# A hybrid attention and Mamba-2 trunk on eight cores: the chunked scan of the prompt with one exponent per weight, its decay sums passed through DRAM as three bf16 parts

## The edit

For the prompt's scan the exponent is taken of `cs_l + (ln dt_s - cs_s)`: the row part comes to PSUM by two bf16 products per 512 columns (a mask of -1e30 and the rows of `cs` as three bf16 parts), and the column part is ScalarE's bias, so an activation covers one head (128 columns). The rows get their layout by a store to DRAM and a load. dt, the sums and their exponents move ahead of, and into, the convolution. The gate of `xdt` falls away, the masked copy of C·B too; all four products with C·B are VectorE's; GpSimd keeps the state's decay, `xD` and the gate `z`. The result of the norm is written to `zs` in bf16, transposed in bf16, and scaled on the way to `hT` by VectorE. All square roots become Ln and Exp, and ScalarE's tables are loaded by hand at stage boundaries. The samples' scan keeps its old form, but for its norm.

```diff
-                e.activation(s[:, 1:2], s[:, 0:1], AF.Sqrt, bias=EPS, scale=1.0 / D).then_inc(*n_rt.inc((u, blocks[n])))
+                e.activation(s[:, 1:2], s[:, 0:1], AF.Ln, bias=EPS, scale=1.0 / D).then_inc(*n_rt.inc((u, blocks[n], "ln")))
+                e.wait_ge(*n_rt.at((u, blocks[n], "ln")))
+                e.activation(s[:, 2:3], s[:, 1:2], AF.Exp, scale=-0.5).then_inc(*n_rt.inc((u, blocks[n])))
...
         norm_act(e, u, range(nb), rows, m["norm"])
+        e.preload_act_table_set(SILU)
...
+        r, wv = R_OF[(u, 12)], wview((u, 12))
+        e.wait_ge(*w_loaded(r))
+        for b in range(NB):
+            for kt in range(8):
+                m = e.matmul(PS[5][:, b * 32:(b + 1) * 32], hT[:, kt, b * 128:(b + 1) * 128], wv[:, kt, :], start=kt == 0, stop=kt == 7)
+        m.then_inc(*dt_mm.inc((u, NB - 1)))
...
+            if step == 5:
+                prep_pe(e, u)
...
-            scan_pe(e, u, 128, len(blocks_of(u)), sc_p, tri, ugt, ones, BcT, CT)
+            pscan_pe(e, u)
...
+        e.wait_ge(*dt_add.at(u))
+        e.activation(dts[:], dts[:], AF.Exp).then_inc(*dt_exp.inc(u))
+        e.wait_ge(*dt_exp.at(u))
+        e.activation(dts[:], dts[:], AF.Ln, bias=1.0).then_inc(*dt_ln.inc(u))
+        if gi >= G0 - 1:
+            e.wait_ge(*dt_ln.at(u))
+            e.activation(lndt[:], dts[:], AF.Ln, bias=1e-30).then_inc(*dt_ln.inc((u, "ln")))
+        e.preload_act_table_set(SILU)
...
+            if step == 6:
+                prep_act(e, u)
+        e.preload_act_table_set(LNEXP)
...
+            if step == 8:
+                prep_dve(e, u)
...
+            if gi >= G0 - 1 and c == 7:
+                nb = len(blocks_of(u))
+                e.wait_ge(*p_cs.at(u))
+                e.dma_start(out=csd[0:3 * nb].rearrange("(p b) h l -> h p b l", p=3),
+                            in_=cs3[:, :, 0:nb * 128].rearrange("h p (b l) -> h p b l", b=nb)).then_inc(*cs_st.dma(u))
+            if gi >= G0 - 1 and c == 8:
+                nb = len(blocks_of(u))
+                e.wait_ge(*cs_st.at(u))
+                e.dma_start(out=csr[0:3 * nb, :], in_=csd[0:3 * nb].rearrange("b h l -> b (h l)")).then_inc(*cs_ld.dma(u))
...
+    def prep_pe(e, u):
+        e.wait_ge(*p_a.at(u))
+        if u[1] >= G0 - 1:
+            for i, b in enumerate(blocks_of(u)):
+                for w, lhs in enumerate((tri, ugt, ones)):
+                    e.matmul(PS[6][:, i * 96 + w * 32:i * 96 + (w + 1) * 32], lhs[:], sa[:, b, :], start=True, stop=True)
+            for i, b in enumerate(blocks_of(u)):
+                x = e.matmul(PS[7][0:32, i * 128:(i + 1) * 128], sa[:, b, :], tri[:], start=True, stop=True)
+            if u != US3:
+                x.then_inc(*p_mm.inc(u))
...
+    def prep_act(e, u):
+        e.preload_act_table_set(LNEXP)
+        e.wait_ge(*p_mm.at(u))
+        if u[1] < G0:
+            e.activation(sdec[:].rearrange("p b h -> p (b h)"), PS[6][:, 96:96 + (NB + 1) * 32], AF.Exp).then_inc(*p_act.inc((u, "state")))
+        if u[1] >= G0 - 1:
+            nb = len(blocks_of(u))
+            e.activation(dec3[:, 0:nb, :].rearrange("p b h -> p (b h)"), PS[6][:, 0:nb * 96], AF.Exp).then_inc(*p_act.inc(u))
+        e.preload_act_table_set(SILU)
...
+            e.tensor_copy(hi, PS[7][0:32, 0:nb * 128]).then_inc(*p_cs.inc((u, 0)))
+            e.wait_ge(*p_cs.at((u, 0)))
+            e.tensor_tensor(cs, PS[7][0:32, 0:nb * 128], hi, ALU.subtract).then_inc(*p_cs.inc((u, 1)))
+            e.wait_ge(*p_cs.at((u, 1)))
+            e.tensor_copy(mid, cs).then_inc(*p_cs.inc((u, 2)))
+            e.wait_ge(*p_cs.at((u, 2)))
+            e.tensor_tensor(cs, cs, mid, ALU.subtract).then_inc(*p_cs.inc((u, 3)))
+            e.wait_ge(*p_cs.at((u, 3)))
+            e.tensor_copy(lo, cs).then_inc(*p_cs.inc(u))
+            e.wait_ge(*dt_ln.at((u, "ln")))
+            e.tensor_tensor(vb[:, 0:nb, :], lndt[:, b0:b0 + nb, :], PS[6][:, 0:nb * 96].rearrange("p (b w) -> p b w", b=nb)[:, :, 0:32], ALU.subtract
+                            ).then_inc(*p_v.inc(u))
+            e.wait_ge(*p_act.at(u))
+            e.tensor_tensor(dte[:, 0:nb, :], dec3[:, 0:nb, 32:64], dts[:, b0:b0 + nb, :], ALU.mult).then_inc(*p_dte.inc(u))
+            e.memset(ssq[:], 0.0).then_inc(*p_dte.inc((u, "zero")))
+
...
+                for gg in range(4):
+                    if k:
+                        e.wait_ge(*d_e.at((u, k - 1, gg)))
+                    p = PS[gg][:, 0:512]
+                    e.matmul(p.rearrange("p (h l) -> p h l", h=4), ident_bf[:], negm[:].unsqueeze(1).to_broadcast([128, 4, 128]), start=True, stop=False)
+                    sel = bsel[:, k // 2:k // 2 + 1] if nb == NB else ones_bf[0:3, 0:1]
+                    e.matmul(p, sel.to_broadcast([3 * nb, 128]), csr[0:3 * nb, (h0 + 4 * gg) * 128:(h0 + 4 * gg + 4) * 128],
+                             start=False, stop=True).then_inc(*d_mm.inc((u, k, gg)))
...
+                for gg in range(4):
+                    e.wait_ge(*d_mm.at((u, k, gg)))
+                    if k:
+                        e.wait_ge(*w_dve.at((u, k - 1, gg)))
+                    for hl in range(4):
+                        h = 16 * (k % 2) + 4 * gg + hl
+                        x = e.activation(Es[gg][:, hl * 128:(hl + 1) * 128], PS[gg][:, hl * 128:(hl + 1) * 128], AF.Exp,
+                                         bias=vb[:, k // 2, h:h + 1])
+                    x.then_inc(*d_e.inc((u, k, gg)))
...
+                r = sq[:, 8 + q0:12 + q0]
+                e.activation(r, sq[:, q0:q0 + 4], AF.Ln, bias=EPS).then_inc(*y_rt.inc((u, k, "ln")))
+                e.wait_ge(*y_rt.at((u, k, "ln")))
+                e.activation(r, r, AF.Exp, scale=-0.5).then_inc(*y_rt.inc((u, k)))
+                e.wait_ge(*y_rt.at((u, k)))
+                for gg in range(4):
+                    e.activation(zs[:, chunk_of(u, k), c0 + gg * 256:c0 + (gg + 1) * 256], yb[:, gg * 256:(gg + 1) * 256], AF.Identity,
+                                 scale=sq[:, 8 + q0 + gg:9 + q0 + gg]).then_inc(*y_n.inc((u, k, gg)))
...
+    def pscan_dve(e, u):
+        n = 2 * len(blocks_of(u))
+        for step in range(n + 4):
+            k = step
+            if k < n:
+                p = PS[pscan_bank(u, "cb", k, 0)]
+                for gg in range(4):
+                    e.wait_ge(*d_e.at((u, k, gg)))
+                    if gg == 0:
+                        e.wait_ge(*cb_mm.at((u, k)))
+                        if k >= 2:
+                            e.wait_ge(*yd_mm.at((u, k - 2, 1)))
+                    e.tensor_tensor(WTs[k % 2][:, 4 * gg:4 * gg + 4, :], Es[gg][:].rearrange("p (h l) -> p h l", h=4),
+                                    p[:, gg * 128:(gg + 1) * 128].unsqueeze(1).to_broadcast([128, 4, 128]), ALU.mult).then_inc(*w_dve.inc((u, k, gg)))
+            k = step - 1
+            if 0 <= k < n:
+                i, h0, yb = k // 2, 16 * (k % 2), ybs[k % 2]
+                if k >= 2:
+                    e.wait_ge(*y_n.at((u, k - 2, 3)))
+                for bk in range(2):
+                    e.wait_ge(*yo_mm.at((u, k, bk)))
+                    e.tensor_tensor(yb[:, bk * 512:(bk + 1) * 512].rearrange("p (h d) -> p h d", h=8),
+                                    PS[pscan_bank(u, "yo", k, bk)][:, 0:512].rearrange("p (h d) -> p h d", h=8),
+                                    dec3[:, i, h0 + bk * 8:h0 + bk * 8 + 8].unsqueeze(2).to_broadcast([128, 8, HD]), ALU.mult).then_inc(*yo_t.inc((u, k, bk)))
+                for bk in range(2):
+                    hv = hst[:, h0 + bk * 8:h0 + bk * 8 + 8, :]
+                    e.wait_ge(*st_cd.at((u, k, bk)))
+                    e.wait_ge(*st_mm.at((u, k, bk)))
+                    e.tensor_tensor(hv, hv, PS[pscan_bank(u, "st", k, bk)][:, 0:512].rearrange("p (h d) -> p h d", h=8), ALU.add
+                                    ).then_inc(*st_ad.inc((u, k, bk)))
+                for bk in range(2):
+                    v = yb[:, bk * 512:(bk + 1) * 512]
+                    e.wait_ge(*yo_t.at((u, k, bk)))
+                    e.wait_ge(*yd_mm.at((u, k, bk)))
...
+                e.tensor_tensor(xw[:], xv, dte[:, k // 2, h0:h0 + 16].unsqueeze(2).to_broadcast([128, 16, HD]), ALU.mult).then_inc(*xw_d.inc((u, k)))
+            k = step - 3
+            if 0 <= k < n:
+                k0 = 8 * (k % 2)
+                e.wait_ge(*y_tr.at((u, k)))
+                e.tensor_tensor(hT[:, k0:k0 + 8, cb_of(u, k)], PSB[pscan_bank(u, "tr", k, 0)][:, 0:1024].rearrange("p (a q) -> p a q", a=8),
+                                nwT[:, k0:k0 + 8].unsqueeze(2).to_broadcast([128, 8, 128]), ALU.mult).then_inc(*yp_out.inc((u, k)))
...
+            k = step
+            if k < n:
+                i, h0 = k // 2, 16 * (k % 2)
+                for bk in range(2):
+                    hv = hst[:, h0 + bk * 8:h0 + bk * 8 + 8, :]
+                    if k >= 2:
+                        e.wait_ge(*st_bf.at((u, k - 2, bk)))
+                    elif u == US3:
+                        e.wait_ge(*ps_act.at("bf"))
```

(130 more changed lines are left out.)

166 lines of the change are left out of this document (107 added, 59 removed).

## The program it belongs to

```python
    cs = jnp.cumsum(dtc * A, axis=2)
    causal = (jnp.arange(T)[:, None] >= jnp.arange(T)[None, :])[:, :, None, None]
    seg = cs[:, :, :, None] - cs[:, :, None]
    lmat = jnp.exp(jnp.where(causal, seg, -jnp.inf))
    cb = jnp.einsum('bclgn,bcsgn->bclsg', Cc, Bc)
    w = cb[..., None] * lmat * dtc[:, :, None]
    y_diag = jnp.einsum('bclsgr,bcsgrp->bclgrp', w, xc)
    decay = jnp.exp(cs[:, :, -1:] - cs)
    states = jnp.einsum('bcsgn,bcsgr,bcsgrp->bcgrpn', Bc, decay * dtc, xc)
    ...
    y_off = jnp.einsum('bclgn,bcgrpn,bclgr->bclgrp', Cc, h_prev, jnp.exp(cs))
    y = (y_diag + y_off).reshape(b, L, SSM_GROUPS, SSM_REP, SSM_HEAD_DIM)
```

## The kernel as it stood

| | |
|---|---|
| time, median of three runs | 5252.77 us (5215.62 to 5425.56) |
| profiled execution: its time / span of its slowest core | 5211.15 us / 5209.6 us |
| busy: PE, VectorE, ScalarE, GpSimd | 3678.3, 2983.1, 2258.6, 1808.9 us |
| scan of group 7, 4400 to 4540 us, busy: PE, VectorE, ScalarE, GpSimd | 55.06, 78.35, 67.30, 75.64 of 140 us |
| granted TensorE clock there / in the convolution ahead of it (4170 to 4362 us) | 0.67 / 0.92 |
| ScalarE table loads, 1.283 us each: at the norm of the scan, ahead of its exponents, at the norms of the sub-layers | 30, 24, 22 |

### Its profile

The page is one execution under the profiler, slowest core; times in us unless marked ns, Lnnn a source line. Parts: engine busy times, 40 slices in busy tenths (PEclk is TensorE's granted clock), DMA queues, the critical chain, the costliest instruction groups (busy, mean ns, idle before and its releaser), DMA issues.

```text
span 5209.6 us, 71395 instructions; the slowest of 8 cores (5170.0 to 5209.6 us)
## 1 busy us (share of the span) xinstructions
PE 3678.3 (71%) x19960; PEld 1949.5 (37%) x19960; DVE 2983.1 (57%) x4520; ACT 2258.6 (43%) x5603; POOL 1808.9 (35%) x1309
## 2 busy tenths in 40 slices
PE   3877877968862588459797467887377885385665
PEld 2333434434331344334343433444333443342433
DVE  1755764674571275736466646558554748463374
ACT  2533633544441354445354444444453634552333
POOL 0331430431352043535044533135531225541162
PEclk9887887978985699779799678898788898696656
DMA  7792321321547433006332014132024231036595
GB/s 162 136 204 98 106 102 62 121 98 64 148 126 146 138 118 106 25 33 170 98 134 98 1 57 158 66 125 82 1 89 142 92 118 50 1 130 153 194 301 186
DMA packets 187875, 577.61 MB, mean 111 GB/s; under 512 B 36096, under 2 KB 115233, under 8 KB 132705
## 3 DMA queue, kind: packets, MB, share of 16 engines
q1 hardware_dynamic: 130450, 514.25, 29.3%
q0 software_dynamic: 57040, 58.79, 8.2%
HBM read 542.72 MB, written 93.13 MB: 122 GB/s over the span
## 4 chain that ended last, share of the span: by engine, by line
PE 39%; DVE 16%; issue 16%; ACT 11%; DMA 10%; POOL 6%; SPq 1%; DVEq 0%; ACTq 0%; POOLq 0%
PE psb L554 13%; PE psb L877 8%; PE psb L702 5%; DVE st L1101 4%; DVE ft L936 2%; PE psb L1002 2%; DMA ring<-w_up 2%; PE psb L1292 2%; DVE hT L517 2%; ACT PT L802 2%; DMA ring<-w_dn 2%; POOL xD L1559 1%; DMA ring<-wscr 1%; PE psb L490 1%; PE psb L1024 1%
## 5 line engine op out<-in xcount | busy, mean ns | idle before, releaser
L877 PE MATMUL psb<-hT,ring 128*128 128x512 bf16 (+1 forms) x4928 | 960.6, 359 | 57.2 <-DVE hT L517 20.8
L929 DVE SCALAR_TENSOR_TENSOR ft<-U,fcw,ft 128x512 f32<-128x512 f32 (+1 forms) x616 | 641.1, 1041 | 65.9 <-DVE ft L936 2.3
L877 PEld LDWEIGHTS psb<-hT,ring 128*128 128x128 bf16 x4928 | 449.5, 102 | 565.8 <-issue 73.5
L1101 DVE SCALAR_TENSOR_TENSOR st<-U,scw,st 128x512 f32<-128x512 f32 x696 | 552.1, 846 | 182.5 <-POOL st L1128 181.1
L954 POOL TENSOR_SCALAR ft<-U,fcw 128x512 f32<-128x512 f32 (+1 forms) x308 | 384.4, 1251 | 700.7 <-ACT U L913 694.4
L554 PE MATMUL psb<-ring,actb 128*128 128x512 bf16 (+1 forms) x2200 | 516.8, 400 | 85.3 <-ACT U L913 62.3
L1128 POOL TENSOR_SCALAR st<-U,scw 128x512 f32<-128x512 f32 x232 | 351.0, 1513 | 611.1 <-ACT U L1070 608.0
L507 ACT ACTIVATE sqn<-xg 128x1024 bf16<-128x1024 f32 (+1 forms) x117 | 123.3, 1054 | 938.6 <-DVE small L534 747.6
L566 DVE TENSOR_TENSOR xg<-xg,psb 128x512 f32<-128x512 f32 (+1 forms) x202 | 126.5, 681 | 663.5 <-PE psb L554 663.4
L947 POOL TENSOR_TENSOR actb<-actb,ft 128x512 bf16<-128x512 bf16 (+1 forms) x308 | 391.6, 1273 | 260.6 <-DVE ft L929 252.5
L936 DVE SCALAR_TENSOR_TENSOR ft<-U,fcw,ft 128x512 f32<-128x512 f32 (+1 forms) x616 | 430.9, 700 | 81.1 <-POOL ft L954 59.2
(11 more groups left out here) (274 smaller groups left out, 6209.9 us busy)
## 6 DMA issues: line engine op xcount, KB each, us to landing
ring<-wscr SPq DMA_DIRECT2D x341, 1024.0 KB, 4.8
wscr<-ring SPq DMA_DIRECT2D x53, 1024.0 KB, 9.5
ring<-w_up POOLq DMA_DIRECT2D x22, 1024.0 KB, 27.0
xg<-xp SPq DMA_DIRECT2D x32, 512.0 KB, 8.9
h0n<-sssm SPq DMA_DIRECT2D x16, 1024.0 KB, 10.6
o_sssm<-hnew SPq DMA_DIRECT2D x16, 1024.0 KB, 7.2
ring<-w_in POOLq DMA_DIRECT2D x12, 1024.0 KB, 21.8
ring<-w_dn POOLq DMA_DIRECT2D x10, 1024.0 KB, 22.1
```

The lines of the kernel that those rows point to most:

```text
L877: x = e.matmul(PS[j % 4][:, 0:Tn], wv[:, kt, q * 128:(q + 1) * 128], hT[:, kt, 0:Tn], start=kt == 0, stop=kt == 7)
L929: e.scalar_tensor_tensor(t[:], u_tile(m, j)[:, 0:Tn], wj[:, 0:1], t[:], op0=ALU.mult, op1=ALU.add).then_inc(*u_t0.inc((u, j)))
L1101: e.scalar_tensor_tensor(t[:], U3[j % 5][:, k:k + T], wj[:, k:k + 1], t[:], op0=ALU.mult, op1=ALU.add).then_inc(*x_t[k].inc((u, j)))
```

## On the chip

The edit saved 9.3% of the run time.

The changed kernel takes 4763.82 us (median) against 5264.19 us before. The ratio is 0.9074, with a 95% interval of 0.8988 to 0.9159.

A forecast was written before the change was run, and what follows sets the result against it. No engine is full; a closed chain through GpSimd, the state and ScalarE sets the scan's pace. Savings of 347, 80 and 20 us less 50 give near -395 off about 5235: 4845 us expected, between 4750 and 4950.

The forecast's parts named there:

- the links: Scan step before: chain from which the change takes table loads, GpSimd's `xdt` and C·B products, TensorE's fp32 products, VectorE's `rhsA`.
- The step was put at 12.5 us: Scan, half a chunk: 22.7 us falls to 12.5, with VectorE some 11, ScalarE about 10.5; 34 steps save 347 us.
- Preparation outside the scan: Dt and decay leave the scan's start: 10 to 15 us per five scans, 8 per history state, about 80 us.
- The price in the convolution: Ahead of the scan: three-part split, its products and dt cost 10 us per SSD stage, 50 us in all.
- The sum: Whole kernel: all savings less the convolution's cost, near -395 us, off about 5235 us.
- The norms: Norms without table loads, together with the hop to VectorE, give perhaps 20 us.
- The way in which it might have been slower: Weights' queue, waiting for sums through DRAM, delays five scans 40 us each; steps save only 88 us: about 5350 us.

## Review

### Why the prediction was right

**Where the 443 us come from.** The profiled executions took 5209.6 us before and 4766.8 after, on the core slowest in both. From VectorE's last product of the convolution to the output projection, groups 4 to 6 lose 104 us each and group 7 loses 106 (199.8 to 93.6 us), 419 in all. Of group 7's share, 83 us are the seven steps between the first and the last state update (152.5 to 69.4), 14 us the way in, up to the first update (26.1 to 12.3), and 9 us the way out, from the last one (21.2 to 11.8). Up to the next norm, group 3 with its one scanned chunk loses 36 us there, and the three pure history groups 18 us each, 53 in all. The convolution ahead takes some of it back: 6 us in each of groups 4 to 7, 11 in group 3 and 7 to 9 in each history group, 59 us together. That makes 449 us, and some 6 are lost elsewhere in these mixers; all other sub-layers together are as long as before, within 1 us.

**The main cause** is that a step of the scan went from 21.8 us in the mean to 9.9 in group 7 (a step is half a chunk, 16 heads, from one state update to the next). The old step was a closed chain through four engines, as the chain of waits before shows:

```profile
4442.03 2.34 POOL xdt L1558
4444.38 2.84 POOL xD L1559
4447.22 2.01 POOL hst L1568 x2
...
4449.39 0.70 DVE hst L1488
...
4451.48 2.02 PE psb L1292 x16
...
4457.86 1.28 ACT L1402
...
4461.46 1.28 ACT L1379
```

GpSimd makes `xdt` (the tokens times dt), `xD` (the tokens times D) and the state's decay one after the other; VectorE's state update, ScalarE's exponent, 2.5 us of TensorE's fp32 products and transposes, ScalarE's copies and norm and its two table loads follow. No engine was busy for more than 58% of the seven steps. The runs price three parts. With Ln and Exp and hand-loaded tables alone, the old kernel's step fell by 2.7 us in the middle of a scan and by 2.2 in the mean, and its time to 0.9859 (0.9826 to 0.9891); with the two loads put back into the new scan, its step rose by 2.5 us. Without `xdt` the old step fell by 1.5 us in the mean, of the product's 2.35, since a second chain, through VectorE's `xw` (the tokens times decay and dt) and TensorE's fp32 products, lay close behind; with `xdt` put back into the new scan, two executions took 4768 and 4771 us against 4758 to 4768. With the decay rows kept as one fp32 value in place of three bf16 parts, the changed kernel took 140 us more (4902 against 4762), TensorE then setting the step.

So in the old step it counted where GpSimd's work stood, more than its amount. GpSimd was idle for 8 us there, waiting for an exponent that comes behind ScalarE's table loads; a product with C·B stood at that wait, and `xdt`, `xD` and the decay stood behind it. In the new step GpSimd waits for TensorE alone, 3 to 4 us, and its decay is done before VectorE needs it. The first line is of before, the second of after:

```profile
4463.49 1.26 POOL L1552 TENSOR_TENSOR WT<-E,CBm 128x512 bf16<-128x512 f32 x1 [8.09 <-ACT E L1379]
```

```profile
4060.59 1.90 POOL L1556 TENSOR_TENSOR xD<-xs_tok,Dbc 128x1024 bf16<-128x1024 bf16 x1 [3.30 <-PE psb L1427]
```

That order was not tried by itself in the old scan. How the rest of the 12 us divides among this order, the copies into `hT` moved to VectorE, and the masked operand `rhsA` that is no longer made was not tried part by part; the chains of before and after show only that these pieces left the step, and `rhsA`, which the prediction counted among the links, does not show in the chain of a middle step before.

**The step was put at 12.5 us and came at 10.5** in the middle of group 7's scan (five steps of 10.3 to 10.8), where a middle step had 22.7. The forecast counted 11 us of VectorE and 10.5 of ScalarE and added waits. Four steps in the middle, after the change:

```profile
4048.69:4090.90 42.21, 34.30 (x183) 14.98 (x182) 36.54 (x48) 35.75 (x128) 27.85 (x16) 0.57 0.00 1
```

That is 9.1 us of VectorE and 8.9 of ScalarE a step: both were over-counted, and the waits were not. VectorE's product `xw` takes 2.0 us instead of 2.8; ScalarE's sixteen narrow exponents take 4.2 us, as counted. With the shorter first and last step the mean is 9.9 us. This term was off by the most: 347 us were forecast for the steps, and the five scans lost 384 between the first state update and the end of the way out.

**Preparation outside the scan** was put at 80 us for five scans and three history groups. The way into the five scans gave 70 us and the history groups 30, after what their convolutions took back, so the mechanism was right and the size 20 us too small.

**The price in the convolution** was put at 50 us for five scans and is 36 us there: 25 in the four full groups, which is 4.1 us of VectorE and some wait for the sums in each, and 11 in group 3. That the history groups pay in their convolution too was not counted.

**The sum** was 397 us in these terms and came at 443: the steps gave 37 us more, the preparation 20 more and the convolution cost 14 less, and 25 went the other way, in the norms and the rest. That these misses partly cancel is luck; the forecast of 4845 us is 81 above the measured 4764 mostly because the gain was 46 us larger and the sum was taken off 5235 us, where the execution profiled before took 5211.

**The norms** were to give 20 us and gave next to nothing. A norm of four blocks that had a table load in it before went from 6.5 to 6.2 us on ScalarE, first square to last, and one without a load from 5.3 to 6.2. The loads fell away, but Ln, its wait and Exp stand one behind the other on ScalarE ahead of the next block's square. After the change the squares of the norm ahead of a FFN start 1.68 us apart:

```profile
4151.78 1.16 ACT sqn L539 x2
...
4153.46 1.16 ACT sqn L539 x2
```

Before, VectorE took the reciprocal beside ScalarE, and the blocks came 1.39 us apart. From the end of group 7's output projection to the FFN's first product it was 12.9 us before and is 13.4 now.

**The way in which it might have been slower**, the weights' queue held up by the trip of the rows through DRAM, did not come about: in group 7 TensorE makes its first products with the rows at 4018.8 us, 7.6 us ahead of VectorE's last product of the convolution (to 4026.38), and there and behind it waits for no DMA.

**What limits the new step** is nearly everything. Taking 1.8 us a step from ScalarE, by exponents of 512 columns that leave out the column part, brought the mean step from 9.8 to 9.2 us and cores 4 to 7 some 27 us, half a per cent, since VectorE was then busy for 26.79 of 30 us and TensorE for 24.55.

### What to carry to other kernels

When no engine of a stage is full, follow the chain through one turn of the loop and count the links, since a product in such a chain costs up to its whole duration and the same product off the chain costs next to nothing (`xdt` on GpSimd: 1.5 us a step in one kernel, at most some 10 us in all in the other). Look for work that stands behind a wait in an engine's program though it does not need what is waited for. Table loads of ScalarE that alternate inside a loop are paid on every turn; one set that holds all functions of the loop removes them, but a reciprocal that another engine made in parallel then becomes a second operation in series. A split of fp32 values into three bf16 parts costs a few microseconds once in a scan and spares TensorE the fp32 form of the product in every step (140 us here).

### What the runs showed of the hardware

- A switch of ScalarE's tables cost the load and nothing more. Two loads of 1.28 us put into a chain with next to no slack made the step 2.5 us longer. The Trainium skill, page "ScalarE: Activation LUTs", section "What ACT_TABLE_LOAD costs", gives 1.28 us for the load and 1.38 us of drain with it. The load agrees; no drain of that size shows in this trace, where the two loads stand 0.01 us apart and the next activation starts 0.01 us after the load.
- TensorE was kept at its low level (1.2 GHz) although it was busy for most of the time. In the convolution ahead it ran at a granted clock of 1.00, busy for 67.27 of 82 us. Its last product of the projection ended at 4014.2 us, it then waited 4.12 us for ScalarE, and the clock fell there: in the 16 us from 4016 it was busy for 7.22 us (0.51). In the scan it stayed at 0.50 from 4050 to 4080 us, busy for 25.13 of 30 us by the records of that level; from 4084.6 to 4091.4 us it was at 1.00 once more.

```profile
4050.00:4080.00 30.00, 25.13 (x116) 10.13 (x113) 25.07 (x32) 26.32 (x96) 20.88 (x12) 0.50 0.00 0
```

- A product with fp32 rows of 512 columns took 2.00 us at the low clock and the bf16 one 0.53 to 0.58. The Trainium skill, page "FP8 and Floating Point Precision", section "TensorE Precision Notes", says that a true fp32 product takes four passes through the array; 2.00 over 0.53 is 3.8, and the trace agrees.
- VectorE's products take longer beside GpSimd's. VectorE's three products of 128 x 2048 bf16 took 13.54 us beside GpSimd's two of the same width, and 6.68 us alone: the first, begun just ahead of GpSimd's, took 2.29 us, the other two 5.7 each. GpSimd's took 5.72 and 5.66 us then. At the convolution's end GpSimd's took 4.04 and 4.06 us, and two products of VectorE beside them 3.77 and 4.10 us instead of 0.74, so that three in a row took 8.45 us instead of 2.42. What GpSimd's two take with VectorE idle no run shows.
